# A transformer layer with an expert lookup: GpSimd asks for a gather only once the gather five places back has landed

## The edit

Both functions that ask for a gather first call a helper. It notes the semaphore and the count that the new gather will reach, and waits for those of the gather five places back in the common order of u and v.

```diff
         NDG = 12
+        FLIGHT = 5
...
+            flying = []
+
+            def keep_short(landed, n):
+
+                flying.append((landed, n))
+                if len(flying) > FLIGHT:
+                    pool.wait_ge(*flying[-1 - FLIGHT])
+
             def ask_u(i):
 
                 t, s = slots[i]
                 if s % (2 * HEAD) == 0:
                     pool.wait_ge(routed, pairs.index((t, s // (2 * HEAD))) + 1)
+                keep_short(u_in[i % NU], 16 * (i // NU + 1))
                 if i >= NU:
                     pool.wait_ge(u_used, i - NU + 1)
...
             def ask_v(j):
 
                 t, s = slots[j]
+                keep_short(v_in[j % NV], 16 * (j // NV + 1))
                 if j < NV:
```

## What the kernel has to compute

```python
def block_fn(hb):
    ...
    top_s, top_pos = lax.top_k(cand, PEER_TOPK)
    e = jnp.take_along_axis(cidx, top_pos, axis=-1)
    g = jax.nn.softmax(top_s, axis=-1)
    act = jax.nn.gelu(jnp.einsum('thkd,td->thk', u_tab[e], hb).astype(jnp.float32))
    return jnp.einsum('thk,thkd->td', (g * act).astype(hb.dtype), v_tab[e])
```

## Baseline

| | us |
|---|---|
| time, median of three runs (1258.1 to 1260.3) | 1258.52 |
| the profiled execution | 1257.35 |
| its span, first to last instruction | 1255.6 |
| first gather issued | 486.06 |
| a u gather on the chain that ended last: issued 1190.85, landed | 1214.17 |
| last matmul of the lookup ends | 1246.7 |
| GpSimd busy with the 288 issues of u (219.5 + 53.2) | 272.7 |
| TensorE busy, whole span | 1032.0 |

### Its profile

The page is one execution under the profiler, slowest core; times in us unless marked ns, Lnnn a source line. Parts: engine busy times, 40 slices in busy tenths (PEclk is TensorE's granted clock), DMA queues, the critical chain, the costliest instruction groups (busy, mean ns, idle before and its releaser), DMA issues.

```text
span 1255.6 us, 12747 instructions
## 1 busy us (share of the span) xinstructions
PE 1032.0 (82%) x3429; PEld 530.0 (42%) x3429; DVE 714.3 (57%) x1713; ACT 235.5 (19%) x570; POOL 654.5 (52%) x787
## 2 busy tenths in 40 slices
PE   6797888999589989899778777777777777778877
PEld 3345666566367767545223222222222222223323
DVE  2238573588414228899576485675675854444442
ACT  1111222121410111233211211212112112021110
POOL 3333334333100003777777777777777777776740
PEclk9698988999799999899999999999999999999989
DMA  6742414496505356999999999999999999999993
GB/s 225 247 154 98 133 50 146 139 305 212 149 1 169 127 196 238 410 409 409 409 409 409 409 410 409 409 410 409 410 409 410 409 409 410 409 410 409 409 399 107
DMA packets 126413, 379.87 MB, mean 303 GB/s; under 512 B 14285, under 2 KB 23625, under 8 KB 126357
## 3 DMA queue, kind: packets, MB, share of 16 engines
q0 software_dynamic: 89408, 312.89, 63.3%
q1 hardware_dynamic: 36948, 66.29, 15.9%
HBM read 377.55 MB, written 1.59 MB: 302 GB/s over the span
## 4 chain that ended last, share of the span: by engine, by line
PE 41%; DMA 31%; POOL 13%; issue 6%; DVE 6%; ACT 2%; SPq 0%; DVEq 0%; ACTq 0%; POOLq 0%
DMA big<-peer_u,oT 18%; DMA big<-peer_v,oT 10%; PE twoA L523 8%; POOL big L966 6%; PE twoA L789 5%; POOL big L955 5%; PE twoD L838 4%; PE twoD L840 4%; PE twoD L740 2%; PE twoA L500 2%; PE twoA L663 2%; POOL r L955 1%; PE twoA L460 1%; DVE big L1616 1%; PE twoD L618 1%
## 5 line engine op out<-in xcount | busy, mean ns | idle before, releaser
L955 POOL DMA_INDIRECT big<-peer_u,oT x232 | 219.5, 946 | 236.9 <-DVEq L1572 163.2
L966 POOL DMA_INDIRECT big<-peer_v,oT x262 | 247.2, 943 | 96.9 <-issue 72.6
L1616 DVE CUSTOM_DVE_ANT_0 big<-big,twoA 128x1024 f32<-128x1024 f32 x128 | 156.4, 1222 | 142.7 <-DMA big<-peer_u,oT 141.6
L1616 DVE CUSTOM_DVE_ANT_0 big<-big,twoD 128x1024 f32<-128x1024 f32 x104 | 126.6, 1218 | 71.3 <-DMA big<-peer_u,oT 70.2
L838 PE MATMUL twoD<-big 128*128 128x512 f32 x176 | 98.9, 644 | 44.5 <-DMA big<-peer_v,oT 39.5
L523 PE MATMUL twoA<-hT,big 128*128 128x288 f32 x448 | 115.4, 418 | 0.0
L838 PE MATMUL twoD<-big,modT 128*128 128x512 f32 x132 | 74.3, 645 | 36.4 <-DMA big<-peer_v,oT 31.1
L523 PEld LDWEIGHTS twoA<-hT,big 128*128 128x128 f32 x448 | 86.8, 196 | 24.4 <-issue 0.8
L840 PE MATMUL twoD<-big 128*128 128x512 f32 x176 | 90.8, 598 | 0.0
L838 PEld LDWEIGHTS twoD<-big 128*128 128x128 f32 x176 | 27.8, 191 | 110.1 <-DMA big<-peer_v,oT 98.3
L921 POOL DMA_DIRECT2D big<-cache_v x64 | 34.2, 535 | 68.1 <-issue 68.1
(11 more groups left out here) (328 smaller groups left out, 1608.2 us busy)
## 6 DMA issues: line engine op xcount, KB each, us to landing
big<-w_ada SPq DMA_DIRECT2D x12, 2048.0 KB, 8.7
big<-w_in SPq DMA_DIRECT2D x5, 2048.0 KB, 8.3
big<-w_in SPq DMA_DIRECT2D x9, 1024.0 KB, 11.3
big<-peer_w_q SPq DMA_DIRECT2D x3, 2048.0 KB, 8.2
big<-peer_v,oT POOLq DMA_INDIRECT x262, 18.0
big<-cache_v POOLq DMA_DIRECT2D x64, 64.0 KB, 2.0
big<-w_out SPq DMA_DIRECT2D x2, 2048.0 KB, 7.9
big<-peer_u,oT POOLq DMA_INDIRECT x232, 17.1
```

The costliest lines, as they stand in the source:

```text
L955: pool.indirect_dma_start(urows[i % NU], None, peer_u, bass.IndirectOffsetOnAxis(ap=eidx[:, t, s:s + 1], axis=0)).then_inc(u_in[i % NU], 16)
L966: pool.indirect_dma_start(vrows[j % NV], None, peer_v, bass.IndirectOffsetOnAxis(ap=eidx[:, t, s:s + 1], axis=0)).then_inc(v_in[j % NV], 16)
L1616: dve.tensor_tensor_reduce(out=urows[i % NU], in0=urows[i % NU], in1=h2tok[t][:, :], scale=1.0, scalar=0.0, op0=ALU.mult, op1=ALU.add, acc ...
```

## Timing with the edit

Run time went up by 1.2%.

The kernel takes 1274.03 us after the change (median of 7 runs, 1268.92 to 1274.49) against 1258.1 us before (8 runs, 1256.59 to 1260.3): the ratio is 1.0117, with a 95% interval of 1.0102 to 1.0132. That is some 15 us more: clear of the noise, and under 2%.

A forecast was written before the change was run, and what follows sets the result against it. The prediction took the stream of 576 gathers to be bound by the transfers themselves. To 1258 us with no slowdown it added about 11 us (560 gathers x 0.02 us), giving 1269 us, range 1256 to 1305 us.

The forecast's parts named there:

- the transfers bound the kernel in this stretch: From about 486 to 1214 us, 576 gathers of 512 KB run at 409 GB/s, 1.28 us each against 1.24 us to issue.
- the change could not gain: On the gather path no byte or instruction is removed and ring buffers hardly held GpSimd; chance of faster 0.06.
- the last gathers keep their place in the queue: At the stream's end, the last gather of u stands at the same place of the queue and comes no sooner.
- slower by about 11 us: Over the gather stream, about 560 gathers x 0.02 us = 11 us more, on the path; chance of slower 0.56.
- the reserve at 1.9 us: Five in flight last 6.4 us; a gather alone needs 4.2 us plus about 0.3 us to issue: 1.9 us slack.
- a ramp: At the stream's start, near 497 us, about five in flight moved some 370 GB/s; part of that shortfall was called this.
- the cadence would be 1.30 us: Time per gather in the stream with five in flight, put at 1.30 us in place of 1.28 us.
- losing as much at every gather as the rate at the start of the stream suggested (73 us): Over the stream, if the whole starting shortfall was due to depth: 560 x 0.13 = 73 us, held for unlikely.

## Afterwards

### Why the prediction was right, and where it was not

The main cause: with five gathers of 1.28 us in flight GpSimd has 6.4 us for a round trip that takes 6.25 us, so the stream keeps its pace only while nothing disturbs it, and each disturbance takes time from the DMA engines that is not made up. Five stalls of some 1.9 us each added on GpSimd cost 10.4 us with five in flight and nothing measurable with twenty. At the five places where GpSimd pauses by itself, and after the instruction fetches of 16 KB, the steps between landings are longer by 16.8 us in all with five in flight, 6.0 us with six, 1.7 us with seven and 1.2 us with twenty.

- **That the transfers bound the kernel in this stretch, and that the change could not gain: right.** The median step from landing to landing stayed at 1.28 us. A wait that looks twenty gathers back takes 1257.56 us against 1258.19 us before, so the added instructions aren't what costs.
- **That the last gathers keep their place in the queue, so that the end moves with the stream: right.** The 558th gather landed 740.3 us after the first issue instead of 728.1 us, and what follows was as long as before.
- **That it gets slower by about 11 us: right in direction and near in size (some 15 us), but by a step that fell.** The prediction put the reserve at 1.9 us, from the 4.2 us that the first gather took on idle engines. With four in flight the DMA engines moved only 335 GB/s, against 409 GB/s before, and a gather still took 6.0 us. The reserve, estimated from that, is 0.15 us. The term that was mis-sized is the length of a round trip in the stream: 6.25 us, not 4.5 us. The 6.2 us that the start of the stream showed were near the true length and were partly put down to a ramp.
- **That the cadence would be 1.30 us in place of 1.28 us throughout: wrong in kind, and that its 11 us came near is luck.** The 1.30 us were chosen between full pace and the rate at the start of the stream, and no disturbance was priced. The undisturbed step is unchanged; the loss comes in episodes. Some begin with GpSimd going on 1.5 us late at five fixed places, some with an instruction fetch that holds one DMA engine for about 1.1 us. Stalls of GpSimd were tried by themselves. The fetches were not; that the steps after them lose 8.1 us with five in flight and nothing with twenty is read from the traces.
- **That losing as much at every gather as the rate at the start of the stream suggested (73 us) was unlikely: right at five, but the edge is one gather away.** A kernel that looks seven gathers back took 1257.16 us, six 1259.26 us, five 1274.03 us, four 1408.08 us.

What makes a gather 6.0 us long in the stream, when it takes 4.2 us alone, stays partly open. The trace has one completion for each of 16 DMA engines: alone, the first came after 3.6 us and the last after 4.2 us; with four in flight the medians are 4.2 and 6.0 us. So most of the growth is spread among the engines, and GpSimd waits for the last of them. No run shows what spreads them.

### What to carry to other kernels

Price the reserve of a bounded queue as depth times the transfer's step, less a round trip measured inside the stream and not on idle engines; an event that stalls the issuing engine or one DMA engine for longer than what is left costs about the difference. With five in flight 0.15 us were left by the estimate, and a stall of 1.9 us cost 1.8 us. Bounding the queue gave nothing here, since an earlier landing was paid for by a later request, and no engine used it. Where a limit is wanted all the same, take one or two places more than the rate alone asks for: five places of 1.28 us covered 6.25 us on paper, and six were what it took.

### What the runs showed that was not expected

The busy share of the DMA engines hides a thin queue. With four in flight it still read 0.94 while the rate was 335 GB/s; with a full queue it was 1.03 at 409 GB/s, so an 18% lower rate shows as 9% less share. The reason is in the packets: the median 4 KB packet took 0.16 us in both, but one in a hundred took over 0.82 us with four in flight against 0.17 us before, and the mean was 0.183 us against 0.163 us.

The 16 DMA engines do not keep together. In the kernel before, the last completion of a gather came 1.9 us after its first at 513 us and 9.15 us after it at 1218 us; what looks like one engine (a completion doesn't tell which it is) fell behind the rest by about 0.95 us at a time, 2 us after an instruction fetch of 8 KB (605.3 us and a landing step of 2.25 us at 607 us, and six more such pairs). Seven of the fourteen 8 KB fetches between 560 and 1160 us are followed by such a step, and one step, at 883 us, has no fetch beside it. What delayed the other engines was free: the nine fetches of 16 KB between 580 and 1160 us, which held an engine for 1.0 to 1.1 us each, have no landing step over 1.45 us beside them. With five in flight the median spread was 1.4 us. The Trainium skill, "DMA: Bandwidth & Descriptors", section "Why a DMA increments its semaphore by 16 and not by 1", says that 16 engines finish independently and that the semaphore counts them; the trace agrees, with 16 completions recorded for each gather after the change.

The same page of the Trainium skill, section "Anatomy of one DMA — SWDGE (gpsimd) path", fits the time of one DMA as 2.0 us plus its bytes over 436 GB/s; an estimate from it for 512 KB is 3.2 us. The first gather of the kernel before agrees: it landed 4.2 us after the start of its issue, and 1.0 us of that is GpSimd's issue itself, which leaves 3.2 us. In the stream with four in flight it is 6.0 us from the same start, and that measured figure, not the one of a gather alone, decides the depth.
